# Even mixer of a two-layer decoder: tables, projections, S5 blocks and the sample's step in another order

## The edit

- The second half gets its own `U` and `VNT`. Its projections, gating units and the first half's GLU are cut into pieces and put between the 16 S5 blocks (`pe_fill`, `act_fill`, `dve_fill`). Half one's gating units and half two's transposes stand ahead of the first block, and so do the statistics of half one's `v`, four chunks at a time.
- The loops of small operations that build the tables become a few wide ones (`dve_setup_b`, `dve_setup_c`); `CM2` is copied out of `CM1` by a DMA; the phase needs one reduction instead of two, and the cosine is taken from the absolute value of the phase. The phases come after half one's gating units.
- `dve_md` writes its second product into the PSUM bank. The small copies of a block's last state go to GpSimd (`pool_job`, `pool_first`).
- The sample's step is done between blocks of half two. Its states are loaded as 128-partition tiles: 8 transposes for 64, and 4 on the way out for 32.

```diff
 
-    V_CHUNKS = lambda st: [(c * 128, 128, c, c // 4) for c in range(8)] + ([(1024, NS, 8, 2)] if st == 1 else [])
     UNITS = lambda st: [(c0, n, ti, h) for (c0, n, ti) in e_tiles(st) for h in range(4)]
...
+    def pool_job(pool, st, j):
+
+        z, q1, q2 = ZZ[j % 2], P1[j % 2], P2[j % 2]
+        g4 = slice(4 * j, 4 * j + 4)
+        pool.wait_ge(*S.scan[st, j, 3])
+        if st == 1 and j == 0:
+            pool.wait_ge(*S.fs[0])
+        pool.tensor_copy(ZL[:, g4], z[:, :, 127]).then_inc(*S.zl(st, j))
+        if st == 0:
+            pool.wait_ge(*S.dm[st, j, 1])
+            pool.tensor_copy(PC1[:, g4], q1[:, :, 128]).then_inc(*S.pc(st, j, 0))
+            pool.tensor_copy(PC2[:, g4], q2[:, :, 128]).then_inc(*S.pc(st, j, 1))
+
+    def pool_first(pool, j):
+
+        g4 = slice(4 * j, 4 * j + 4)
+        was = job_before(1, j, 2)
+        pool.wait_ge(*S.yj[was])
+        pool.wait_ge(*S.pc[0, 7, 1])
+        pool.tensor_copy(P1[j % 2][:, :, 0], PC1[:, g4]).then_inc(*S.p_first(j, 0))
+        pool.tensor_copy(P2[j % 2][:, :, 0], PC2[:, g4]).then_inc(*S.p_first(j, 1))
...
+        for j in range(8):
+            pool_job(pool, 0, j)
+        for j in range(8):
+            pool_first(pool, j)
+            pool_job(pool, 1, j)
+            if j == 4:
+                pool_out(pool, 0)
...
                 pe.wait_ge(*S.bms[7])
-        xa = take_bank_at(pe, 2 * (j % 2), ("xa", st, j), "md", (st, j, 1))
-        xs = take_bank_at(pe, 2 * (j % 2) + 1, ("xs", st, j), "md", (st, j, 1))
+        xa = take_bank_at(pe, 2 * (j % 2), ("xa", st, j), "md", (st, j, 0))
...
-    def pe_half(pe, st):
-        units = UNITS(st)
-        pe_v(pe, st, 0, 4)
-        if st == 0:
...
-                pe_unit(pe, st, c0, n, ti, h)
-            pe_yj(pe, st, j)
-            pe_xj(pe, st, j + 2)
-        if st == 1:
-            bk = take_e(pe, ("gtok",), "gss", (0,))
-            pe.wait_ge(*S.gtok[0])
-            for h in range(4):
-                ins = pe.transpose(bk[:, h * NS:(h + 1) * NS], GTOK[:, h * 128:(h + 1) * 128], ident[:NS, :NS])
-            ins.then_inc(*S.gtok_tr(0))
...
+    def pe_fill(pe, s):
+
+        units = UNITS(1)
+        if s == 0:
+            pe_a(pe, 1, 0, 5)
+        elif s == 1:
+            pe_a(pe, 1, 5, 9)
+        elif s == 2:
+            pe_u(pe, 1)
+        elif s == 3:
+            pe_yt(pe, 0, 0)
+            pe_v(pe, 1, 0)
+            pe_v(pe, 1, 1)
+        elif s == 4:
+            pe_v(pe, 1, 2)
+            pe_v(pe, 1, 3)
+            pe_v(pe, 1, 4)
+        elif s == 5:
+            pe_yt(pe, 0, 1)
+            for u in units[0:3]:
+                pe_unit(pe, 1, *u)
+        elif s == 6:
+            for u in units[3:6]:
+                pe_unit(pe, 1, *u)
+            pe_gtok(pe)
+        elif s == 7:
+            for u in units[6:12]:
+                pe_unit(pe, 1, *u)
+            pe_yt(pe, 0, 2)
+        elif s == 9:
+            pe_yt(pe, 0, 3)
+        elif s == 10:
+            pe_glu(pe, 0, 0)
+        elif s == 11:
+            pe_glu(pe, 0, 1)
+        elif s == 12:
+            pe_yt(pe, 1, 0)
+            pe_sample_state(pe)
+        elif s == 13:
+            pe_sample_y(pe)
+        elif s == 14:
+            pe_yt(pe, 1, 1)
+            pe_sample_glu(pe)
...
     def pe_even(pe):
         pe.wait_ge(*S.identb[0])
-        pe_x(pe, 0)
-        pe_a(pe, 0)
+        pe_x(pe, 0, 0, 8)
+        pe_v(pe, 0, 0)
+        pe_a(pe, 0, 0, 8)
         pe_u(pe, 0)
-        pe_setup(pe)
-        pe_half(pe, 0)
-        pe_x(pe, 1)
-        pe_a(pe, 1)
-        pe_yt(pe, 0, 3)
-        pe_u(pe, 1)
-        pe_glu(pe, 0)
-        pe_half(pe, 1)
+        pe_setup_bm(pe)
+        pe_v(pe, 0, 1)
+        pe_rowsum(pe)
+        pe_setup_k(pe)
+        for u in UNITS(0):
+            pe_unit(pe, 0, *u)
+        pe_x(pe, 1, 0, 9)
+        pe_xj(pe, 0, 0)
+        for s in range(16):
+            if s == 8:
+                pe_swap(pe, 0)
+            if s:
+                pe_yj(pe, (s - 1) // 8, (s - 1) % 8)
+            if s < 15:
+                pe_xj(pe, (s + 1) // 8, (s + 1) % 8)
+            pe_fill(pe, s)
+        pe_swap(pe, 1)
+        pe_yj(pe, 1, 7)
         pe_yt(pe, 1, 3)
+        pe_glu(pe, 1, 0)
...
     def act_tables(act, hb):
+
         g = slice(16 * hb, 16 * hb + 16)
-        for sc, (ph, tab) in enumerate(((PH, SIN8), (PHC, COS8))):
-            act.wait_ge(*S.phase[hb, sc])
-            act.activation(tab[:, g, :], ph, AF.Sin, scale=2.0 * math.pi).then_inc(*S.table(hb, sc))
+        act.wait_ge(*S.phase[hb])
+        act.wait_ge(*S.km[7])
+        act.activation(COS8[:, g, :], SIN8[:, g, :], AF.Abs).then_inc(*S.turns(hb))
+        act.wait_ge(*S.turns[hb])
+        act.activation(COS8[:, g, :], COS8[:, g, :], AF.Sin, bias=SGN[:, 2:3], scale=-2.0 * math.pi
+                       ).then_inc(*S.table(hb, 1))
+        act.activation(SIN8[:, g, :], SIN8[:, g, :], AF.Sin, scale=SGN[:, 1:2]).then_inc(*S.table(hb, 0))
...
+        sp.wait_ge(*S.cm1[1])
+        sp.wait_ge(*S.km[7])
+        for h in range(2):
+            sp.dma_start(out=CM2[64 * h:64 * h + 64, :, :], in_=CM1[64 - 64 * h:128 - 64 * h, :, :]
+                         ).then_inc(*S.cm2.dma(h))
...
+    def dve_setup_b(dve, hb):
+        g = slice(16 * hb, 16 * hb + 16)
+        lre = LRE[:, g, 7::-1].unsqueeze(3).to_broadcast([128, 16, 8, 16])
+        lim = LIM[:, g, 7::-1].unsqueeze(3).to_broadcast([128, 16, 8, 16])
+        dve.tensor_tensor(BMT[:, g], powers(BB1, hb, 8), lre, ALU.mult).then_inc(*S.bmt0(hb))
+        small(dve, TDB, powers(BB2, hb, 8), lim, ALU.mult)
+        dve.wait_ge(*S.bmt0[hb])
+        dve.tensor_tensor(BMT[:, g], BMT[:, g], TDB, ALU.add).then_inc(*S.bmt(hb))
+        dve.wait_ge(*S.bmt[hb])
...
+    def dve_setup_phase(dve, hb):
+
+        g = slice(16 * hb, 16 * hb + 16)
+        f8 = F8[:, g].unsqueeze(2).to_broadcast([128, 16, 128])
+        small(dve, SIN8[:, g, :], f8, TAU.unsqueeze(1).to_broadcast([128, 16, 128]), ALU.mult)
+        dve.tensor_copy(PHI.bitcast(I32), SIN8[:, g, :]).then_inc(*S.fi("s", hb))
+        dve.wait_ge(*S.fi["s", hb])
+        dve.tensor_tensor(SIN8[:, g, :], SIN8[:, g, :], PHI.bitcast(I32), ALU.subtract).then_inc(*S.phase(hb))
+        dve.wait_ge(*S.phase[hb])
...
     def dve_md(dve, st, j):
-        if j > 7:
-            return
         dve.wait_ge(*S.xj[st, j])
-        if j >= 2:
-            dve.wait_ge(*S.dm[st, j - 2, 1])
-            dve.wait_ge(*S.zl[st, j - 2])
-        elif st == 1:
-            dve.wait_ge(*S.dm[0, j + 6, 1])
-            dve.wait_ge(*S.zl[0, j + 6])
+        if st == 0 and j in (0, 4):
+            dve.wait_ge(*S.table[j // 4, 1])
+            dve.wait_ge(*S.table[j // 4, 0])
+        was = job_before(st, j, 2)
+        if was:
+            dve.wait_ge(*S.dm[was + (1,)])
+            dve.wait_ge(*S.zl[was])
         dve.tensor_tensor(ZZ[j % 2], r4(bank(("xa", st, j))), sl4(COS8, j), ALU.mult).then_inc(*S.md(st, j, 0))
-        dve.tensor_tensor(TT[j % 2], r4(bank(("xs", st, j))), sl4(SIN8, j), ALU.mult).then_inc(*S.md(st, j, 1))
+        xs = r4(bank(("xs", st, j)))
+        dve.tensor_tensor(xs, xs, sl4(SIN8, j), ALU.mult).then_inc(*S.md(st, j, 1))
         dve.wait_ge(*S.md[st, j, 1])
-        dve.tensor_tensor(ZZ[j % 2], ZZ[j % 2], TT[j % 2], ALU.add).then_inc(*S.wad(st, j))
+        dve.tensor_tensor(ZZ[j % 2], ZZ[j % 2], xs, ALU.add).then_inc(*S.wad(st, j))
 
...
                                    0.0 if st == 0 else ZINIT[:, g:g + 1], ALU.mult, ALU.add).then_inc(*S.scan(st, j, gi))
         dve.wait_ge(*S.scan[st, j, 3])
-        if j >= 2:
-            dve.wait_ge(*S.yj[st, j - 2])
-        elif st == 1:
-            dve.wait_ge(*S.yj[0, j + 6])
-        if st == 1:
-            if j == 0:
-                dve.wait_ge(*S.pc[0, 7, 1])
-            dve.tensor_copy(q1[:, :, 0], PC1[:, g4]).then_inc(*S.p_first(j, 0))
-            dve.tensor_copy(q2[:, :, 0], PC2[:, g4]).then_inc(*S.p_first(j, 1))
+        was = job_before(st, j, 2)
+        if was:
+            dve.wait_ge(*S.yj[was])
+            if was[0] == 0:
+                dve.wait_ge(*S.pc[was + (1,)])
         dve.tensor_tensor(q1[:, :, 1:129], z, sl4(COS8, j), ALU.mult).then_inc(*S.dm(st, j, 0))
         dve.tensor_tensor(q2[:, :, 1:129], z, sl4(SIN8, j), ALU.mult).then_inc(*S.dm(st, j, 1))
-        dve.tensor_copy(ZL[:, g4], z[:, :, 127]).then_inc(*S.zl(st, j))
-        if st == 0:
-            dve.wait_ge(*S.dm[st, j, 1])
-            dve.tensor_copy(PC1[:, g4], q1[:, :, 128]).then_inc(*S.pc(st, j, 0))
...
-    def dve_half(dve, st):
-        units = UNITS(st)
-        dve_v(dve, st, 0, 4)
-        dve_md(dve, st, 0)
-        dve_v(dve, st, 4, 6)
...
-        for j in range(4):
-            for u in units[2 * j:2 * j + 2]:
-                dve_gate(dve, st, *u)
-            dve_md(dve, st, j + 2)
-            dve_job(dve, st, j + 1)
...
     def dve_even(dve):
-        dve_setup(dve)
-        dve_half(dve, 0)
-        dve_glu(dve, 0)
```

(198 more changed lines are left out.)

699 lines of the change are left out of this document (314 added, 385 removed).

## What the kernel has to compute

```python
def _even_mixer(x, s0, ...):                    # x (B, T, 1024)
    z = x @ w_in                                # 1024 -> 3 * 512
    u_a, u_b, v_b = z[..., :512], z[..., 512:1024], z[..., 1024:]
    y_a, s_last = _s5(u_a, s0, ...)
    v_n = _layer_norm(v_b, sgu_g, sgu_bn)
    y_b = u_b * _spatial_gate(v_n, sgu_w, sgu_b)        # per chunk of 128 positions, 4 heads
    return concatenate([y_a, y_b], -1) @ w_out, s_last, v_n

def _s5(u, s0, ...):                            # 32 groups of 16 channels, 64 complex states each
    lam_bar = exp(lam * dt); b_bar = ((lam_bar - 1) / lam) * b
    s = scan(lam_bar, b_bar @ u)                # s[t] = lam_bar * s[t-1] + b_bar @ u[t]
    g = gelu(real(c_mat @ s) + d_skip * u)
    return g * sigmoid(g @ glu_w + glu_b), s[last]
```

## The kernel as it stood

| | |
|---|---|
| median of three runs | 1887.22 us |
| the profiled execution, its own time | 1889.73 us |
| its span, slowest core | 1888.2 us |
| spans of the eight cores | 1866.2 to 1888.2 us |
| busy: TensorE, VectorE, ScalarE, GpSimd | 82%, 57%, 47%, 4% |
| mean granted TensorE clock of the eight cores | 0.913 to 0.921 |

### One profiled run, no edit

The page is one execution under the profiler, slowest core; times in us unless marked ns, Lnnn a source line. Parts: engine busy times, 40 slices in busy tenths (PEclk is TensorE's granted clock), DMA queues, the critical chain, the costliest instruction groups (busy, mean ns, idle before and its releaser), DMA issues.

```text
span 1888.2 us, 30777 instructions; the slowest of 8 cores (1866.2 to 1888.2 us)
## 1 busy us (share of the span) xinstructions
PE 1551.7 (82%) x9248; PEld 830.3 (44%) x9349; DVE 1081.5 (57%) x2255; ACT 879.2 (47%) x2173; POOL 73.1 (4%) x181
## 2 busy tenths in 40 slices
PE   2536685678999997768999977999999775799997
PEld 1323443443444443324444434666446422466643
DVE  7847448437665441386664466777343458577735
ACT  3421451436554331476554136666243258666621
POOL 2000000000010000000000000000000000000000
PEclk9867797669999999979999988999999888899999
DMA  9210111334866009405766234655704760366371
GB/s 162 28 13 1 18 34 40 65 119 79 134 108 117 1 29 210 103 1 104 130 120 131 101 106 81 122 114 102 29 3 113 173 149 1 81 118 117 58 42 57
DMA packets 58281, 156.45 MB, mean 83 GB/s; under 512 B 23931, under 2 KB 24187, under 8 KB 48681
## 3 DMA queue, kind: packets, MB, share of 16 engines
q0 software_dynamic: 17888, 93.89, 29.8%
q1 hardware_dynamic: 40233, 60.60, 13.8%
HBM read 231.82 MB, written 18.07 MB: 132 GB/s over the span
## 4 chain that ended last, share of the span: by engine, by line
PE 60%; DVE 16%; DMA 9%; issue 7%; ACT 5%; SPq 3%; DVEq 1%; ACTq 0%; POOLq 0%
PE bank L957 16%; PE bank L962 15%; PE bank L981 15%; DMA arena<-gsd 3%; PE bank L1185 2%; DMA gsd<-arena 2%; DVE arena L1998 2%; PE bank L909 2%; PE bank L1159 2%; PE bank L1164 2%; DVE arena L819 1%; DVE arena L2229 1%; SPq L1085 1%; PE bank L1680 1%; DMA cfs<-arena 1%
## 5 line engine op out<-in xcount | busy, mean ns | idle before, releaser
L957 PE MATMUL bank<-arena 128*128 128x512 bf16 (+2 forms) x1744 | 344.5, 340 | 4.7 <-ACT arena L771 2.2
L962 PE MATMUL bank<-arena 128*128 128x512 bf16 (+2 forms) x1748 | 344.3, 339 | 2.2 <-DVE arena L1049 1.6
L981 PE MATMUL bank<-arena 128*128 128x512 bf16 (+1 forms) x1465 | 323.4, 380 | 1.8 <-issue 0.2
L1057 DVE SCALAR_TENSOR_TENSOR arena<-arena 128x512 f32<-128x512 f32 (+2 forms) x220 | 141.9, 645 | 191.8 <-ACT arena L1023 190.9
L962 PEld LDWEIGHTS bank<-arena 128*128 128x128 bf16 x1760 | 172.8, 98 | 138.9 <-issue 5.5
L957 PEld LDWEIGHTS bank<-arena 128*128 128x128 bf16 x1760 | 172.3, 98 | 139.4 <-issue 7.0
L981 PEld LDWEIGHTS bank<-arena 128*128 128x128 bf16 (+1 forms) x1496 | 145.4, 98 | 174.2 <-issue 1.7
L1018 ACT COPY arena<-bank 128x512 f32<-128x512 f32 (+2 forms) x220 | 110.4, 502 | 225.4 <-PE bank L957 225.3
L795 DVE SCALAR_TENSOR_TENSOR arena<-arena,bank 128x512 f32<-128x512 f32 (+1 forms) x136 | 91.0, 685 | 191.9 <-PE bank L981 168.3
L783 ACT ACTIVATE bank<-arena 128x512 f32<-128x512 f32 (+1 forms) x136 | 81.3, 597 | 169.4 <-DVE arena L816 106.0
L1023 ACT ACTIVATE arena<-bank,arena 128x512 f32<-128x512 f32 (+2 forms) x220 | 154.9, 704 | 0.0
(11 more groups left out here) (252 smaller groups left out, 1815.0 us busy)
## 6 DMA issues: line engine op xcount, KB each, us to landing
arena<-w_gu POOLq DMA_DIRECT2D x44, 1024.0 KB, 10.2
arena<-w_dn POOLq DMA_DIRECT2D x44, 512.0 KB, 12.7
arena<-gsd SPq DMA_DIRECT2D x48, 263.0 KB, 8.5
arena<-xp SPq DMA_DIRECT2D x16, 512.0 KB, 8.0
arena<-lngb SPq DMA_DIRECT2D x8, 1024.0 KB, 10.3
arena<-w_inc POOLq DMA_DIRECT2D x8, 1024.0 KB, 10.0
yp<-arena SPq DMA_DIRECT2D x16, 512.0 KB, 2.7
gsd<-arena SPq DMA_DIRECT2D x16, 263.5 KB, 10.6
```

Source lines behind the costliest of these rows:

```text
L957: ins = pe.matmul(gb[:, :n], sv[:, k, j * 128:(j + 1) * 128], XB[:, k, c0:c0 + n], start=k == 0, stop=k == 7)
L962: ins = pe.matmul(ub[:, :n], sv[:, k, 256 + j * 128:256 + (j + 1) * 128], XB[:, k, c0:c0 + n], start=k == 0, stop=k == 7)
L981: ins = pe.matmul(bk, HID[:, k, c:c + n], WDN[:, k, h * 512:(h + 1) * 512], start=k == 0, stop=k == NH - 1)
L1057: dve.scalar_tensor_tensor(aa[:, :p], g[:, 1:1 + p], colP(fcw + NH + hj), aa[:, :p], ALU.mult, ALU.add).then_inc(*S.tap1(st, l, r))
```

## Measured

Faster: a run takes 4.8% less time than it did.

The changed kernel takes 1797.96 us, against 1887.22 us before. Over all executions of both kernels the ratio is 0.9521 (95% interval 0.9499 to 0.9542), 90 us less. Executions in which a die ran at a lower clock are left out of this ratio and of all that follow. The profiled execution took 1797.57 us, its slowest core's span is 1796.0 us (before 1888.2), and the mean granted clock of its cores is 0.930 to 0.938 (before 0.913 to 0.921).

The account below looks back on a forecast made before the run. The order of work, no engine, bounds the even mixer: 120 (set-up) + 155 (steps) + 17 (tail) + 25 (waits) puts the projection at 317 us, 92 earlier; 1887 - 92 + 3 gives 1798 us, range 1768 to 1832.

Parts of the forecast that it names:

- No engine bounds the mixer, the order of the work does: Even mixer, from the span's start to the first output projection: no engine is the limit, the order of work is.
- Set-up: first block at about 120 us, 20 us earlier: Set-up before the S5 blocks: less VectorE work but more TensorE work ahead, first block at about 120 us, 20 us earlier.
- 35 to 40 us off: Set-up: one phase reduction in place of two, `CM2` by DMA and wide operations take off 35 to 40 us.
- some 30 us of TensorE more: Set-up: half one's gating units and half two's transposes, some 30 us of TensorE, now come before the first block.
- 16 steps, together about 155 us: S5 blocks with pieces between them: 7 to 12 us for most steps, the longest 17 us, together about 155 us.
- The 2.2 us: Each block step: 2.2 us for `y` and the next `xa`, `xs`, added to TensorE's piece, against VectorE's 4.9 us plus pieces.
- The sample's 41 us vanish into late steps: Sample's step: its 41 us vanish into late block steps, since TensorE there mostly waited.
- Tail of 17 us: After the blocks: the last `y`, GELU and GLU take 17 us.
- 25 us of waits not seen: Before the output projection: a lump of 25 us for unseen waits for banks, table switches and loads.
- The stages behind may lose a few us of clock: Stages after the mixer: they keep their work, but a denser start may cost a few us of clock; 3 us added.
- The way to the slower side, hand-overs to GpSimd that stall the steps: Block steps: GpSimd hand-overs and strictly ordered pieces stall, 17 us instead of 9.7 per step, time 1940 us; slower 0.02.

## Review

### Why the prediction was right, point by point

The kernel got 90 us faster (1887.22 to 1797.96 us, ratio 0.9521), and the forecast was 1798 us. The main cause is that work of TensorE, VectorE and the sample that stood in a row now stands side by side, together with a shorter set-up on VectorE. Each of three parts is measured by undoing it: half two's TensorE work between half one's S5 blocks (with the pieces put back in lumps behind the blocks, the kernel was 24 us slower), the cheaper tables on VectorE, which are ready before TensorE comes to them (with 30 us of narrow loops put back, 23 us slower, 8 of them by a lower clock of TensorE), and the sample's step inside the blocks of half two (put back behind the last GLU, 7 us slower). All three undone together cost 55 us. The other 35 us were not taken apart by a run of their own. The trace with all three undone places them: against the kernel before, its set-up is 11.2 us longer, the stretch from the first block to half two's second 19.5 us shorter, the rest of half two 18.1 us shorter, and the sample with the wait behind it 9.1 us shorter. What makes these differences is argued and not tested: half one's GLU stands in half two's blocks instead of between the halves, the gating units stand one place earlier (which also lengthens the set-up), the phases are reduced once and not twice, and the sample's loads and transposes are fewer.

- **No engine bounds the mixer, the order of the work does.** Right for the blocks, the GLU and the sample, not for the set-up: there VectorE was busy for 74.7 of the 85.5 us before the short convolution, TensorE stood waiting for it for the last 26.4, and taking work off VectorE paid. The stages behind the mixer did not change: from the first row of the output projection to the end it is 1480.1 us, before 1479.3 us.
- **Set-up: first block at about 120 us, 20 us earlier.** The first block came at 128.4 us, 13.4 us earlier. This is the term of the sum that was mis-sized. It was not added up from its parts either: 35 to 40 us off and some 30 us of TensorE more, one after the other, make 5 to 10 us, and how far the two would overlap was not said. VectorE's busy time up to the first block, without the gating units and the statistics of `v`, fell from 93.1 to 59.6 us, a little less than forecast. The tables for the short convolution are ready at 66.9 us, before at 110.2 us, because the phases, 22 us long in the kernel before, also moved behind them. On the other side the short convolution's products take 14.8 us where they took 9.8, since the diagonal term became products too (at a granted clock of 1.00, before 0.73), and half two's transposes wait 8.8 us for ScalarE, which makes sines and cosines ahead of the last copies. After that wait TensorE's granted clock is 0.50 up to the first block.
- **16 steps, together about 155 us, each as long as the longer of the two engines' parts.** Right: from the first rotation of the first block to the last operation of the last block it is 155.1 us (128.4 to 283.5), and the longest step, forecast at 17 us, is 16.3 us. With the pieces taken out, a block of half one goes round in some 7.5 us. A piece of 3 us on TensorE was free (6.9 us for the step), and one of 7 us cost 0.8 us (8.2 us). The 2.2 us that the sum puts down for TensorE's part of the round trip, `y` and the next `xa` and `xs`, hold only at the lower clock: those 20 products took 2.1 us in a step of half two at a granted clock of 0.50, and 1.1 us in half one (137.9 to 139.0) at full clock.
- **The sample's 41 us vanish into late steps.** Right in kind, but the 41 us were not all the sample's: in the kernel before its chain took 24.1 us behind the last GLU product (371.4 to 395.5), and 13.3 us more were VectorE's wait for the load of the convolution's state, which did not vanish. In the changed kernel the sample costs 5.9 us inside the steps; put back behind the GLU it is a chain of 15.7 us. The projection then starts 7.3 us later, because the blocks before it end earlier and the wait for the load behind it gets shorter by 3.4 us.
- **Tail of 17 us.** 17.4 us, from 283.5 to 300.9 us.
- **25 us of waits not seen.** 8 of them are the late first block. Another 15 are a single wait with a name: VectorE waits ahead of the output projection for a load of the convolution's state that only the next layer reads; that load waits for two stores of 8 KB, and the second takes 10.0 us to land among the loads of rows and gains and a scratch store of 1 MB. With the wait moved to that layer the projection started 13.1 us earlier and the kernel took 0.9472 of the time before, 9 us less than the changed kernel. The kernel before had a wait of 13.3 us for the same load, and its profile showed it; the sum counted it under the sample.
- **The stages behind may lose a few us of clock.** They took 0.8 us longer, and their mean granted clock is 0.95 as before. The mean granted clock over the whole span rose, from 0.913 to 0.921 up to 0.930 to 0.938; in the set-up from 25 to 130 us it was 0.80 and is 0.89.
- **The way to the slower side, hand-overs to GpSimd that stall the steps.** It did not come. In half two a step with only a few transposes beside it is 7.9 us, and TensorE starts 0.2 to 0.3 us after VectorE's last operation. The copies on GpSimd do take 0.6 to 0.7 us there and end within 0.1 us of VectorE's own last operation, but by the order of the program they belong to the block after, so TensorE has a whole step until it needs them.

That the total came out to the microsecond is luck: the late first block and the wait for the load were covered by a term put down as a lump, not by reading them.

### What to carry to other kernels

Where two engines hand a block to and fro, find the round trip of a bare block and each engine's share of it, then place other work in pieces no longer than the other engine's share: a step costs the longer of the two sums, and this way of adding gave 155 us for 16 steps where 155.1 were measured. Take TensorE's share at the clock that the step will have: with pieces beside the blocks the clock was up, and it fell from 2.1 to 1.1 us here. Before such a change, list the waits that stand at the stage's end for something that only a later stage reads: the wait for the convolution's state stood in the profile of the kernel before with 13.3 us, and one moved line gave 9 us. A shorter set-up on one engine is worth only what lies past the other engine's slack, and what it is worth rises if the wait also lowers TensorE's clock: 30 us of work put back on VectorE moved the short convolution by 14.6 us, and the kernel took 23 us more.

### What the runs showed of the hardware

**A wait cost TensorE's clock long after it was over.** In the changed kernel TensorE comes to the short convolution from dense products and does it in 14.8 us at a granted clock of 1.00, which is 2.4 GHz. With 30 us more of VectorE ahead of it TensorE first stands idle for 14.7 us, and the same products then take 22.4 us, all at 0.50, 1.2 GHz, though the profile shows TensorE busy in 22.4 of 22.5 us. Behind them come the dense products of the gating units: the first unit is still at the lower level (3.6 us for its first eight products, 1.9 us for those of the next), and over the whole 17.9 us the clock is 0.90. In the kernel before, whose short convolution has no products for the diagonal, it came after 26.4 us of waiting and reached the higher level on its way: 0.50 in its first 1.5 us, 0.77 over the other 8.4 us. Why it came back there and not here stays open. The Trainium skill, "TensorE: Matmul & The Clock Gate", Part 1, has it that the throttled state is the default and activity releases it. The fall and the return in the dense stretch agree with that. A stretch that the profile shows as busy stayed at the lower level for 22 us all the same.

**A small copy on GpSimd took three times as long beside a VectorE product of two SBUF inputs.** The copies of 128x4 bf16 of the changed kernel, two of them while VectorE's products ran and two while it stood idle:

```profile
233.68 0.70 POOL L1489 COPY arena<-arena 128x4 bf16<-128x4 bf16 x1
...
234.31 0.68 POOL L1490 COPY arena<-arena 128x4 bf16<-128x4 bf16 x1
...
258.59 0.22 POOL L1489 COPY arena<-arena 128x4 bf16<-128x4 bf16 x1
258.71 0.21 POOL L1490 COPY arena<-arena 128x4 bf16<-128x4 bf16 x1
```

The Trainium skill, "GPSIMD Engine Reference", 1. Specifications, says that GpSimd shares its SBUF interfaces with VectorE and contends with instructions of two SBUF inputs; the trace agrees, with 0.70 us beside such a product and 0.22 us without. Beside an operation of VectorE that reads one input from a PSUM bank such a copy took 0.19 us (at 187.56 us of the changed kernel).

**A store of 8 KB took 10.0 us to land among large transfers.** In the changed kernel it was issued behind a scratch store of 1 MB, which took 9.4 us, and two loads of rows of 512 KB each. The load of 128 KB issued after it had landed took 2.1 us.
